# Reordering the input of an attention layer: queries ahead of keys and values, half of the gate projection among the attention steps

**Profile.** The page is one execution under the profiler, slowest core; times in us unless marked ns, Lnnn a source line. Parts: engine busy times, 40 slices in busy tenths (PEclk is TensorE's granted clock), DMA queues, the critical chain, the costliest instruction groups (busy, mean ns, idle before and its releaser), DMA issues. The chain is left out here.

```text
span 1198.9 us, 16388 instructions; the slowest of 8 cores (1184.4 to 1198.9 us)
## 1 busy us (share of the span) xinstructions
PE 1039.4 (87%) x5757; PEld 834.1 (70%) x5757; DVE 775.2 (65%) x1486; ACT 474.5 (40%) x982; POOL 372.7 (31%) x539
## 2 busy tenths in 40 slices
PE   2579998999998999999996769867889896999577
PEld 1257887888787777777773768756778675897445
DVE  6765466655782987777786686655446666537574
ACT  3467451232222233332333365335333444651562
POOL 0400011345655777777773311111101100000130
PEclk9689999999998999999997879988889889899689
DMA  7970634364555655665646586799434422451003
GB/s 241 310 227 27 130 91 118 106 157 134 137 149 155 175 163 158 175 177 160 177 144 209 167 245 154 178 234 255 112 96 116 133 95 89 144 173 36 1 19 88
DMA packets 186002, 175.32 MB, mean 146 GB/s; under 512 B 58248, under 2 KB 151808, under 8 KB 184768
## 3 DMA queue, kind: packets, MB, share of 16 engines
q1 hardware_dynamic: 145088, 117.48, 36.2%
q10 hardware_dynamic: 36288, 39.35, 10.5%
q0 software_dynamic: 4544, 17.44, 5.9%
HBM read 132.73 MB, written 41.51 MB: 145 GB/s over the span
## 5 line engine op out<-in xcount | busy, mean ns | idle before, releaser
L1013 PE MATMUL pg<-hT,w_hl 128*128 128x512 f32 (+1 forms) x384 | 150.6, 392 | 10.8 <-DVE w_hl L896 6.6
L1015 PE MATMUL pg<-hT,w_hl 128*128 128x512 f32 (+1 forms) x384 | 145.1, 378 | 0.0
L1014 PE MATMUL pg<-hT,w_hl 128*128 128x512 f32 (+1 forms) x384 | 144.9, 377 | 0.0
L1126 PE MATMUL p_bank<-hT,w_hl 128*128 128x512 f32 x256 | 104.9, 410 | 3.4 <-PEq L621 3.4
L1127 PE MATMUL p_bank<-hT,w_hl 128*128 128x512 f32 x256 | 101.3, 396 | 0.0
L1128 PE MATMUL p_bank<-hT,w_hl 128*128 128x512 f32 x256 | 100.7, 393 | 0.0
L1687 DVE TENSOR_TENSOR slab_parts<-slab_raw,slab_parts 128x1024 fp32r<-128x1024 f32 (+1 forms) x80 | 74.1, 955 | 38.5 <-ACT slab_parts L1680 38.1
L1741 POOL DMA_DIRECT2D ada_and_rows<-in_ada_w x64 | 33.1, 523 | 201.3 <-DVE ada_and_rows L1749 148.1
L1013 PEld LDWEIGHTS pg<-hT,w_hl 128*128 128x128 f32 x384 | 73.6, 192 | 26.3 <-issue 8.2
L896 DVE TENSOR_TENSOR w_hl<-w_raw,w_hl 128x512 fp32r<-128x512 f32 x48 | 37.7, 805 | 83.6 <-ACT w_hl L691 83.2
L1015 PEld LDWEIGHTS pg<-hT,w_hl 128*128 128x128 f32 x384 | 73.4, 191 | 10.8
(11 more groups left out here) (575 smaller groups left out, 2603.3 us busy)
## 6 DMA issues: line engine op xcount, KB each, us to landing
w_raw<-in_ev_w_in SPq DMA_DIRECT2D x50, 256.0 KB, 4.2
ada_and_rows<-in_ada_w POOLq DMA_DIRECT2D x64, 192.0 KB, 6.3
arena<-in_ada_w SPq DMA_DIRECT2D x8, 1024.0 KB, 20.4
u_d<-stage ACTq DMA_DIRECT2D x32, 256.0 KB, 3.5
s5w_d<-gate_sums ACTq DMA_DIRECT2D x32, 256.0 KB, 3.7
s_region<-u_d SPq DMA_DIRECT2D x64, 128.0 KB
s_wt<-s5w_d SPq DMA_DIRECT2D x32, 256.0 KB
m_d<-m_blk ACTq DMA_DIRECT2D x32, 256.0 KB, 4.5
```

Source lines behind the costliest of these rows:

```text
L1013: nc.tensor.matmul(out, w[:, 0, k, :], x[:, 0, k, :], start=(k == 0), stop=False)
L1014: nc.tensor.matmul(out, w[:, 0, k, :], x[:, 1, k, :], start=False, stop=False)
L1015: last = nc.tensor.matmul(out, w[:, 1, k, :], x[:, 0, k, :], start=False, stop=(k == KC - 1))
L1126: nc.tensor.matmul(out, w(0, k), x(0, k), start=(k == 0), stop=False)
```

**Old kernel.**

| what | value |
|---|---|
| median of 3 runs | 1203.7 us (1197.46 to 1228.94) |
| profiled execution, its own time | 1200.7 us |
| its span, slowest core | 1198.9 us |
| spans of the cores | 1184.4 to 1198.9 us |
| granted TensorE clock of the cores, share of full | 0.918 to 0.932 |
| TensorE matmul busy | 1039.4 us (87%) |
| VectorE, ScalarE, GpSimd busy | 775.2, 474.5, 372.7 us |

**Reference program.**

```python
def swa_layer(hn, positions, w_in, q_g, k_g, sinks, w_out):
    bsz, seq, _ = hn.shape
    proj = hn @ w_in.astype(F32)
    q, k, v, z = jnp.split(proj, [A_Q, A_Q + A_KV, A_Q + 2 * A_KV], axis=-1)
    q = rope_partial(rmsnorm(q.reshape(bsz, seq, A_HEADS, A_HEAD_DIM), q_g), positions)
    k = rope_partial(rmsnorm(k.reshape(bsz, seq, A_KV_HEADS, A_HEAD_DIM), k_g), positions)
    v = v.reshape(bsz, seq, A_KV_HEADS, A_HEAD_DIM)
    a = sliding_window_attention(q, k, v, sinks)
    return (a * jax.nn.silu(z)) @ w_out.astype(F32)
```

**Modification.** The slab order becomes queries, keys and values, z. The z weights are laid out in halves of the columns, two blocks of rows to a slab: four slabs (the first half of z) are multiplied in `attend_in`, and four (the second half) in `attend`, one after the scores of each of the first four steps, in the banks of the output projection; `hT` is kept alive for them. The second half's gate is made there by Tanh instead of Silu. Rotation now works on the scaled, not yet normalized units and comes ahead of the multiplication by the reciprocal norm, with the product with the cosine on GpSimd; queries come first, and the norms of queries and of keys are found apart. Semaphores and buffers follow; they are left out below, as are the same renamings of slab numbers in the block before.

```diff
@@ -1694,7 +1694,7 @@
 Y_AHEAD = 3
-GLU_SLAB, QKVO_SLAB, OUT_SLAB, KV_SLAB, Q_SLAB, Z_SLAB, LAST_SLAB = 0, KC, 2 * KC, 4 * KC, 5 * KC, 6 * KC, 7 * KC
+GLU_SLAB, QKVO_SLAB, OUT_SLAB, Q_SLAB, KV_SLAB, Z_SLAB, LAST_SLAB = 0, KC, 2 * KC, 4 * KC, 5 * KC, 6 * KC, 7 * KC
...
@@ -1711,9 +1711,10 @@
             for part in range(2) for n in range(2) for j in range(KC // 2)]
     w = a["od_w_in"][0]
     q, kv, z = (slice(0, AH * AD), slice(AH * AD, AH * AD + 2 * AKV * AD), slice(AH * AD + 2 * AKV * AD, 2 * AH * AD + 2 * AKV * AD))
+    out += [[(whole, rows(w, k)[:, q])] for k in range(KC)]
     out += [[(lambda t: t[:, 0:2 * AKV * AD], rows(w, k)[:, kv])] for k in range(KC)]
-    out += [[(whole, rows(w, k)[:, q])] for k in range(KC)]
-    out += [[(whole, rows(w, k)[:, z])] for k in range(KC)]
+    out += [[(lambda t: t[:].rearrange("p (k n) -> p k n", k=2),
+              w[:, z].rearrange("(j k p) (h n) -> h j p k n", k=2, p=P, h=2)[half, j])] for half in range(2) for j in range(KC // 2)]
 
     wo = a["od_w_out"][0].rearrange("(c a r d) n -> c r a d n", c=2, a=2, r=4)
...
@@ -2717,11 +2718,10 @@
-        hT = sb("a_hT", [P, 2, KC, OT], F32R)
+        hT = m.a_hT
...
@@ -2730,33 +2730,37 @@
-        rinv, root, var, tmp = (sb(f"a_{n}", [32, OT]) for n in ("rinv", "root", "var", "tmp"))
+        root, var, tmp = (sb(f"a_{n}", [32, OT]) for n in ("root", "var", "tmp"))
+        rinv = [sb(f"a_rinv_{n}", [32, OT]) for n in "qk"]
...
-        zb = [x for b in bank[0:4] for x in halves_of(b)]
-        turnb, ssq, aux = bank[6:8], bank[4], bank[5:8]
+        zb = [x for b in bank[0:2] for x in halves_of(b)]
+        turnb, ssq, swaps, spreads = bank[0:2], (bank[4], bank[3]), bank[5:7], (bank[7], bank[4])
...
+        unit = lambda p: (p + 2) % TILES
...
@@ -2791,6 +2795,10 @@
                 pool.wait_ge(made, 10)
+                for p in range(TILES):
+                    i = unit(p)
+                    pool.wait_ge(swapped, p + 1)
+                    nc.gpsimd.tensor_tensor(qa(i), qa(i), m.cos[:, cols_of(i)], ALU.mult).then_inc(cosed, 1)
...
@@ -2813,40 +2821,53 @@
-                def high(i):
-                    act.wait_ge(roped, i + 1)
-                    nc.scalar.copy(hi_of(i), qa(i)).then_inc(t_hi, 1)
+                def high(p):
+                    act.wait_ge(roped, p + 1)
+                    nc.scalar.copy(hi_of(unit(p)), qa(unit(p))).then_inc(t_hi, 1)
+
+                def standard(e):
+                    cols = slice(HALO, OT) if e == 0 else slice(0, OT)
+                    act.wait_ge(var_ready, e + 1)
+                    nc.scalar.activation(root[:, cols], var[:, cols], ACT.Sqrt).then_inc(sd_ready, 1)
...
-                for i in range(KV_SLAB + 4, KV_SLAB + 6):
+                for i in range(Q_SLAB + 4, Q_SLAB + 6):
                     slabs.round(act, i)
                 for k in range(KC):
                     evacuate(k)
-                for i in range(KV_SLAB + 6, Q_SLAB + 6):
+                for i in range(Q_SLAB + 6, KV_SLAB + 6):
                     slabs.round(act, i)
                 act.wait_ge(gain_ready, 1)
+                for i in range(2, 6):
+                    scale(i)
+                slabs.round(act, KV_SLAB + 6)
+                for i in range(6, TILES):
+                    scale(i)
+                for i in range(KV_SLAB + 7, Z_SLAB + 1):
+                    slabs.round(act, i)
+                standard(0)
+                for i in range(Z_SLAB + 1, Z_SLAB + 4):
+                    slabs.round(act, i)
                 for i in range(2):
                     scale(i)
                 for t in range(NT):
                     values(t)
-                for i in range(Q_SLAB + 6, Z_SLAB + 5):
+                for i in range(Z_SLAB + 4, Z_SLAB + 6):
                     slabs.round(act, i)
-                for i in range(2, TILES):
-                    scale(i)
-                slabs.round(act, Z_SLAB + 5)
-                act.wait_ge(var_ready, 1)
-                nc.scalar.activation(root[:], var[:], ACT.Sqrt).then_inc(sd_ready, 1)
-                for i in range(2):
-                    slabs.round(act, Z_SLAB + 6 + i)
-                for i in range(TILES):
-                    high(i)
-                for n in range(KC):
-                    act.wait_ge(*bank_done(z_done, z_used, n))
-                    nc.scalar.activation(m.zt[:, n], zb[n], ACT.Silu).then_inc(z_read, 1)
+                high(0)
+                high(1)
+                standard(1)
+                for p in range(2, TILES):
+                    high(p)
+                    if p in (4, 6):
+                        slabs.round(act, Z_SLAB + 4 + p // 2)
+                act.wait_ge(z_used, KC // 2)
+                for n in range(2):
+                    nc.scalar.activation(m.zt[:, 2 * n:2 * n + 2].rearrange("p n t -> p (n t)"), bank[n][:], ACT.Silu).then_inc(z_read, 1)
...
@@ -2859,20 +2880,36 @@
-                def rope(i):
-                    c, w = cols_of(i), width(i)
-                    o = other[i % 2][:, 0:w]
-                    v.wait_ge(swapped, i + 1)
-                    dve.add(tt(o, aux[(2 * i) % RING][:, 0:w], m.sin[:, c], ALU.mult))
-                    L(tt(qa(i), qa(i), m.cos[:, c], ALU.mult))
+                def turn(p):
+                    i = unit(p)
+                    o = other[p % 2][:, 0:width(i)]
+                    v.wait_ge(swapped, p + 1)
+                    tt(o, swaps[p % 2][:, 0:width(i)], m.sin[:, cols_of(i)], ALU.mult).then_inc(swap_read, 1)
+                    v.wait_ge(swap_read, p + 1)
+                    v.wait_ge(cosed, p + 1)
                     L(tt(qa(i), qa(i), o, ALU.add))
-                    v.sem_inc(aux_read, 1)
-                    v.wait_ge(spread, i + 1)
-                    tt(qa(i), qa(i), aux[(2 * i + 1) % RING][:, 0:w], ALU.mult).then_inc(roped, 1)
-
-                def low(i):
-                    v.wait_ge(t_hi, i + 1)
+
+                def finish_unit(p):
+                    i = unit(p)
+                    v.wait_ge(spread, p + 1)
+                    tt(qa(i), qa(i), spreads[p % 2][:, 0:width(i)], ALU.mult).then_inc(roped, 1)
+
+                def low(p):
+                    i = unit(p)
+                    v.wait_ge(t_hi, p + 1)
                     tt(lo_of(i), qa(i), hi_of(i).bitcast(F32), ALU.subtract).then_inc(t_lo, 1)
+
+                def variance(e):
+                    cols = slice(HALO, OT) if e == 0 else slice(0, OT)
+                    v.wait_ge(summed, e + 1)
+                    ts(var[:, cols], ssq[e][0:32, cols], 1.0 / AD, EPS, ALU.mult, ALU.add).then_inc(var_ready, 1)
+
+                def inverse(e):
+                    cols = slice(HALO, OT) if e == 0 else slice(0, OT)
+                    v.wait_ge(sd_ready, e + 1)
+                    v.wait_ge(var_ready, e + 1)
+                    rsqrt_steps(nc, L, var[:, cols], root[:, cols], rinv[e][:, cols], tmp[:, cols])
+                    v.sem_inc(rinv_ready, 1)
 
                 v.wait_ge(squared, NT)
                 ts(stat[:, 1], stat[:, 0], 1.0 / D, EPS, ALU.mult, ALU.add).then_inc(mean_ready, 1)
-                for i in range(KV_SLAB + 4, KV_SLAB + 6):
+                for i in range(Q_SLAB + 4, Q_SLAB + 6):
                     slabs.rest(v, i)
                 for k in range(KC):
                     parts(k)
-                for i in range(KV_SLAB + 6, Z_SLAB + 6):
-                    slabs.rest(v, i)
-                v.wait_ge(summed, 1)
-                ts(var[:], ssq[0:32, 0:OT], 1.0 / AD, EPS, ALU.mult, ALU.add).then_inc(var_ready, 1)
-                v.wait_ge(sd_ready, 1)
-                v.wait_ge(var_ready, 1)
-                rsqrt_steps(nc, L, var[:], root[:], rinv[:], tmp[:])
-                v.sem_inc(rinv_ready, 1)
-                for i in range(2):
-                    slabs.rest(v, Z_SLAB + 6 + i)
-                for i in range(TILES):
-                    rope(i)
-                    if i:
-                        low(i - 1)
-                low(TILES - 1)
                 v.wait_ge(m.late_in, 48)
                 v.wait_ge(made, 10)
                 nc.vector.tensor_copy(m.first[:, P:2 * P], m.mask[:, P:2 * P]).then_inc(multiplied, 1)
                 ts(m.first[:, 0:P], m.mask[:, 0:P], m.halo[:, 0:1], None, ALU.add).then_inc(multiplied, 1)
+                for i in range(Q_SLAB + 6, Z_SLAB + 1):
+                    slabs.rest(v, i)
+                turn(0)
+                turn(1)
+                variance(0)
+                slabs.rest(v, Z_SLAB + 1)
+                inverse(0)
+                for p in range(2, KC):
+                    turn(p)
+                    if p in (3, 5):
+                        slabs.rest(v, Z_SLAB + 2 + p // 3 - (p == 3))
+                for p in range(2):
+                    finish_unit(p)
+                for i in range(Z_SLAB + 4, Z_SLAB + 6):
+                    slabs.rest(v, i)
+                variance(1)
+                low(0)
+                finish_unit(2)
+                low(1)
```

(177 more changed lines are left out.)

**Outcome.** The edit saved 1.1% of the run time.

The changed kernel took 1188.8 us in the median of 11 runs (1184.2 to 1207.0); the kernel before, over as many runs of the same comparison, 1203.7 us (1196.3 to 1249.1). The ratio is 0.9891, with a 95% interval of 0.9866 to 0.9916: about 13 us less, inside the range, past the middle of the forecast.

The account below looks back on a forecast made before the run. TensorE was taken to bound the projections, a chain through all engines the attention steps. Input stage 12 us shorter less attention's 4.5 gives about 7.5 us off the profiled 1200.7: 1193 us, range 1183 to 1204.

Parts of the forecast that it names:

- moving half of the gate takes 13.0 us out of the input stage: Input stage: the gate projection's 192 matmuls take 26.0 us, so moving half of them saves 13.0 us there.
- the input stage shortens by 12 us: Input stage: net of the savings from moved matmuls, stage end and norms, against new waits and wider slabs, about 12 us.
- a shorter end of 2 us: End of the input stage, 9.0 us long: rotation done earlier and half the activations left save 2 us.
- 1.5 us of waiting for the norms saved: Input stage: TensorE's wait on the norms, 8.0 us with 6.53 busy, gives 1.5 us less.
- 3 us of new waits: Input stage: VectorE and ScalarE must turn queries, round slabs and invert two norms in a shorter stage, costing 3 us.
- 1.5 us for wider slabs: Ahead of the input stage: the four slabs prepared there are twice as wide, costing 1.5 us.
- 4.4 us of VectorE's work aside: Rotation in the input stage: the cosine products, 4.4 us, leave VectorE for GpSimd.
- attention grows by 4.5 us: Attention: moved slabs fit only partly into TensorE's waits, so the steps take back about 4.5 us.
- 4 us for the first step: First attention step: its moved slab, about 6.5 us at half clock, lengthens the step by about 4 us.
- 1 us for each of the next three: Second to fourth attention steps: each grows by about 1 us from its moved slab.
- 2 us back: Later attention: a busier TensorE gets full clock sooner, returning some 2 us, while the gate's extra operations take some back.
- The way to a slower kernel that the prediction named: Slab rounding queued behind rotation starves TensorE; four moved slabs cost 26 us at half clock, little hidden: about 1210 us.

**Why the time came out inside the range, and where the sum was off.**

**The main cause.** The gain of about 13 us has two parts, and neither is the plain removal of 13 us of matmuls. Count the input stage (from the first square of the norm to the first scores) and attention (from there to the first output product) together: the kernel before takes 157.4 to 160.3 us. With new order and rotation alone it takes 150.0 on seven of eight cores and 147.0 on the eighth, whose clock in attention was higher (ratio 0.9931), with the move of half the gate alone 153.5 to 154.3 (0.9966), with both 147.0 (0.9891). So order and rotation are worth 7.4 to 10.3 us without the move and 7.0 with it; the move is worth 3.4 to 6.3 us alone and 3.0 on top of them, beside that eighth core nothing. The larger part is the reordering: it ends the rotation before the last gate matmuls, which then also cover the table load and half of the Silu operations, and what follows the start of the last gate matmul shrinks from 9.3 to 1.7 us.

**Step: moving half of the gate takes 13.0 us out of the input stage.** The matmuls were sized right (12.7 us for the half that stayed), but the stage was not shortened by their full length. Put back into the stage, they lengthen it by 8.1 us, from 93.5 to 101.6: they take 11.8 us there, and TensorE's wait for the end of the block falls from 5.1 to 1.4 us, because they also cover the last units' rotation and part of the Silu work. In the order of before, where the rotation has still more need of cover, the move shortened the stage by 7.3 to 7.6 us of 108.7.

**Step: the input stage shortens by 12 us.** It shortened by 15.0 to 15.4. The prediction added a shorter end of 2 us and 1.5 us of waiting for the norms saved, and took off 3 us of new waits and 1.5 us for wider slabs. The end gave 1.9 us, 9.3 to 7.4. The wait of 1.5 us on the norms is gone, and with it a stretch of half clock behind it. TensorE waited 2.3 us on VectorE for the rotation, for the 3 forecast. The wider slabs cost nothing: from the first square of the norm to the first projection passed 16.1 us before and after. The 13.3 us of matmuls that went (26.0 less 12.7), 1.9 and 1.5 less 2.3 make 14.4 of some 15.2 us. The step that failed is the split of this between the two parts of the change: beside the move, the prediction booked order and rotation at 2 + 1.5 - 3 - 1.5, a loss of 1 us. They bring 7.1 us to the stage without the move (101.6 for 108.7) and 7.8 with it (93.5 for 101.3). Inside the stage, two parts of them were measured. With the product with the cosine on VectorE instead of GpSimd the stage is 3.7 us longer, with half of the gate moved (97.2 for 93.5) and with the whole gate in the stage (105.3 for 101.6). With the rotation kept until the norms are known it is 3.9 us longer (105.5 for 101.6). Queries first without either of them was not run.

**Why VectorE's relief mattered.** The prediction only set 4.4 us of VectorE's work aside, without a price for it. The whole input stage of the changed kernel, core 4, then of the same kernel with the product back on VectorE, core 4 and core 1 (length, busy time of PE, PEld, DVE, ACT, POOL, granted clock, DMA share, GB/s):

```profile
1006.00:1099.60 93.60, 76.68 (x492) 65.62 (x493) 54.96 (x101) 46.36 (x95) 11.14 (x20) 0.89 0.35 101
...
1002.70:1100.00 97.30, 79.53 (x492) 68.70 (x493) 57.06 (x111) 46.35 (x95) 2.98 (x10) 0.86 0.36 98
...
1002.90:1098.30 95.40, 76.89 (x494) 65.73 (x494) 57.06 (x111) 46.48 (x95) 2.99 (x10) 0.90 0.35 98
```

VectorE was relieved of 2.1 us and not of 4.4, because other work of its own took longer beside GpSimd: the ten additions of the rotation 5.9 us for 4.5, a single one 0.89 us where it overlaps a product on GpSimd and 0.43 where it does not, and the subtractions for the slabs 21.8 us for 20.9. With the product on VectorE, core 4 and four more cores lost 3.7 us. TensorE's idle time grew by 0.9 us of that; the other 2.8 are the same matmuls at a lower clock, which fell to its lower level for 3.4 us behind each of two waits. Core 1 had the first of these waits with the same length, 1.7 us, and kept its full clock up to the last gate slab; it waited 1.6 us more than the changed kernel and lost 1.8. So the relief is worth 1.8 us with the clock kept, and the fall of the clock made it 3.7. The kernel before had such a stretch too: 1.5 us of waiting stood in an 8.0 us stretch with a clock of 0.83, while the changed kernel shows 1.00 from the keys and values to the last gate slab. The Trainium skill says, on the page "TensorE: Matmul & The Clock Gate", Part 1, that the clock gate has two states, 1.2 or 2.4 GHz, and is set by how busy the engine has been. The trace agrees on the cores compared here: 24 gate matmuls take 3.14 us at a granted clock of 1.00, and 5.34 us behind a wait of 1.58 us, in a stretch with a mean clock of 0.52. Two cores of the kernel before, with 0.81 over 91 us of the projections, show neither level; there the measurement decides.

**Step: attention grows by 4.5 us.** The terms given for it, 4 us for the first step, 1 us for each of the next three and 2 us back, make 5 us with nothing yet for the gate's operations, so 4.5 was already too low by its own sum. Attention grew from 48.6 to 51.6 us up to 53.5: by 4.9 or 1.9 us. The first step was forecast 4 us longer and is 3.0 longer, the first moved slab taking 5.17 us; the next three were forecast 1 us longer each and are together 0.2 longer. Attention as a whole: before on cores 0 and 4, with new order and rotation alone on cores 4 and 5, the changed kernel on core 4, and the changed kernel with 92 of the 96 moved matmuls left out on cores 0 and 1:

```profile
1103.30:1154.90 51.60, 36.88 (x225) 25.08 (x225) 32.54 (x110) 31.26 (x98) 15.14 (x8) 0.63 0.08 21
1120.80:1169.40 48.60, 33.78 (x224) 23.70 (x224) 31.83 (x109) 31.08 (x98) 15.14 (x8) 0.70 0.06 13
...
1114.00:1162.50 48.50, 33.37 (x225) 23.77 (x225) 31.84 (x109) 31.17 (x98) 15.14 (x8) 0.72 0.06 14
1104.50:1149.50 45.00, 28.55 (x224) 20.21 (x224) 31.72 (x109) 30.92 (x98) 15.15 (x8) 0.85 0.07 14
...
1099.60:1153.10 53.50, 42.66 (x320) 34.04 (x320) 31.47 (x111) 32.23 (x100) 15.16 (x8) 0.85 0.05 12
...
1095.60:1144.20 48.60, 32.42 (x228) 22.89 (x228) 31.44 (x111) 32.07 (x100) 15.15 (x8) 0.80 0.06 14
1092.60:1147.10 54.50, 40.08 (x228) 27.13 (x228) 32.11 (x112) 32.60 (x100) 15.14 (x8) 0.63 0.08 20
```

The clock decides much of it. In the changed kernel it is 1.00 from the second step on, where it had been 0.50 for the first 15.2 us, so the moved slabs pay part of their own price. Without the moved matmuls attention takes 48.6 to 49.9 us on seven cores, 3.6 to 4.9 less than with them, though they take 14.6 us; on the eighth, with a clock of 0.63, it takes 54.5, more than with them. At a clock of 0.85 both with and without the move, the move costs attention 8.5 us (53.5 for 45.0) and gives the stage 8.4 (93.6 for the 102.0 of that core). What the move adds to order and rotation is thus seen only where attention without it runs at the lower clock; that is one core of one execution.

The forecast gain of 2 us later on did not come beside two cores of before and came in part beside four: from the fifth scores to the first output product passed 32.0 us, for 30.3 before on the two and 33.3 on the four. There TensorE waits 4.6 us, in two pieces, for the product with the gate, which waits for the second half's Tanh, and the clock falls back to 0.50. The waits in attention, core 4, of the kernel before and then of the changed kernel:

```profile
PE b_pv L3163 <- ACT b_pT L3051: 9.7, 6, 2.5
...
PE b_pv L3241 <- ACT b_pT L3117: 5.8, 4, 3.2
PE b_psc L3220 <- PEq L2765: 5.1, 1, 5.1
PE b_pv L3241 <- DVE b_y L3176: 4.6, 2, 2.9
...
DVE z_gate L3182 <- ACT z_gate L3130: 4.9, 2, 2.4
```

The waits on `b_y` stay at 4.8 us with the moved matmuls left out, so they come from the gate's operations and not from the matmuls. In part they stand in for older ones: TensorE's waits before the products with the values are 5.8 + 4.6 = 10.4 us, for 9.7 before. That placing Tanh ahead of a step's exponentials would return them was not tried.

**The choice of Tanh.** The page "ScalarE: Activation LUTs" of the Trainium skill, section "Table sets: the hidden batching unit", puts exp and tanh into one set, so that going from one to the other needs no load. The trace agrees; ScalarE goes from the exponentials through Tanh to the copies without one (timeline of ScalarE, changed kernel):

```profile
1126.41 0.19 ACT L3109 ACTIVATE b_stat<-b_stat 128x4 f32<-128x4 f32 x1
1126.51 0.57 ACT L3130 ACTIVATE z_gate<-o_out 128x512 f32<-128x512 f32 x1
1126.99 1.04 ACT L3117 COPY b_pT<-b_t 128x512 f32<-128x512 f32 x2
```

Each of the two loads around Silu takes 1.28 us (kernel before, core 4):

```profile
1116.91 1.28 ACT L2849 ACT_TABLE_LOAD   x1
1118.20 2.32 ACT L2849 ACTIVATE z_gate<-a_bank 128x256 f32<-128x256 f32 x8
1120.79 1.28 ACT L3042 ACT_TABLE_LOAD   x1 [0.27 <-PEq L2761]
```

**What the outcome rests on.** The forecast was 7.5 us less, counted from the profiled 1200.7, in a range from 18 us less to 3 us more; the medians differ by 14.9 us and the ratio stands for 13. That the total lay inside this range is in part luck, as two mistakes offset each other: the move was booked at 13.0 - 4.5 = 8.5 us and is worth 3.0 beside the other part, and the other part was booked at a loss of 1 us and is worth 7. The way to a slower kernel that the prediction named, the moved slabs at their half-clock price with TensorE starved, did not happen: only the first slab was slow. Still open is why attention before took 48.6 us on two cores and 51.6 on four with the same instructions. The traces show where they part, 36 us after the first scores: there the granted clock falls to 0.50 for 7 us on the two and up to the end, 16 us, on the four. What holds it down was not tried.

**What to carry to other kernels.**

Matmuls that move out of a stage take their cover with them: before crediting their busy time, see what the other engines still have to finish behind the last matmul, since here 13 us moved and 3 to 6 us came of it. Order the work so that the longest chain of the other engines begins first and ends before the last independent matmuls, as this took the time behind the start of the last gate matmul from 9.3 to 1.7 us. Where TensorE is the bound, price a wait of one to two microseconds twice, with the clock kept and with the slow clock behind it: here the same change cost 1.8 us on a core that kept its clock and 3.7 on five that did not.

**What the hardware showed that was not expected.**

The price of a short wait: with the product with the cosine on VectorE, 0.9 us more of idle time on TensorE went with 3.7 us more time on five cores, while a sixth lost 1.8 us. With the whole gate in the input stage, the slow stretches behind two such waits ran at 0.68 and 0.64 of the clock for 5.3 and 4.7 us. The changed kernel has a first wait of the same length in that place, 1.7 us, and three of some 0.2 us where the other had one of 0.7, and its clock stayed at 1.00 there. But so did that of the sixth core, with waits of 1.67, 0.68, 0.68 and 0.86 us; what tips it was not set apart.

GpSimd, at 827 ns for a product that VectorE does in 443, still shortened the stage, because it works beside VectorE. It did not do so for free: it did 8.1 us of work to make VectorE's 2.1 us less, as some operations of VectorE stretch while a product runs on GpSimd (additions of the changed kernel, core 4, first VectorE, then GpSimd):

```profile
1066.00 0.43 DVE L2890 TENSOR_TENSOR a_scaled<-a_scaled,a_other 128x256 f32<-128x256 f32 x1
1066.92 0.89 DVE L2890 TENSOR_TENSOR a_scaled<-a_scaled,a_other 128x256 f32<-128x256 f32 x1
...
1066.80 0.73 POOL L2801 TENSOR_TENSOR a_scaled<-a_scaled,gate_sums 128x256 f32<-128x256 f32 x1 [3.11 <-PE a_bank L2970]
```
